# Rotary embedding of a second attention block: partner rows by VectorE from SBUF in place of a permutation product on TensorE

## The diff under test

The columns of queries and keys are laid out so that the partners of a rotation are 32 partitions apart, in the weights, the gains and the tables alike. ScalarE multiplies by the learned gain as it copies a tile out of PSUM. VectorE then rotates the tile before it is normalised: four multiplications, each of 32 partitions with the sine written 32 partitions away, one of the whole tile with the cosine, and a sum; the sums of the heads' squares are still taken from the tile as it left PSUM. Later VectorE multiplies the rotated tile by the spread reciprocals. The ten products with the permutation matrix, the matrix, and the waits about them are gone. The variance now stands behind the rotation of five tiles in VectorE's order.

```diff
@@ TensorE
                 for t in range(5):
                     if t >= 2:
-                        pe.wait_ge(qn_ready, qn_n.now())
+                        pe.wait_ge(fin_done, fin_n.now() + t + 2)
                     q_spread(t)
-                    if t >= 1:
-                        pe.wait_ge(qn_ready, qn_n.next())
-                        if t >= 3:
-                            pe.wait_ge(fin_done, fin_n.now() + t + 1)
-                        nc.tensor.matmul(ps[4 + (t - 1) % 2][:], perm16, qk2[:, t - 1, :],
-                                         start=True, stop=True).then_inc(post_done, 1)
                     unit(t % 2, DC, h_hi, h_lo)
-                pe.wait_ge(qn_ready, qn_n.next())
-                pe.wait_ge(fin_done, fin_n.now() + 6)
-                nc.tensor.matmul(ps[4][:], perm16, qk2[:, 4, :], start=True, stop=True).then_inc(post_done, 1)
                 for t in range(5, 8):
                     unit(t % 2, DC, h_hi, h_lo)
@@ ScalarE
                 for t, bank in enumerate((2, 3, 0, 1, 0)):
                     act.wait_ge(unit_done[t % 2], ud_n[t % 2].next())
-                    nc.scalar.activation(qk2[:, t, :], ps[bank][:], ACT.Copy)
+                    if t == 0:
+                        act.wait_ge(gains_ready, lay + 1)
+                    gain = qg8[:] if t < 4 else v2_all[:, lay, 41:42]
+                    nc.scalar.activation(qk2[:, t, :], ps[bank][:], ACT.Copy, scale=gain).then_inc(qk_evicted, 1)
                     nc.scalar.activation(sqt[:, t, :], ps[bank][:], ACT.Square).then_inc(bank_free[t % 2], 1)
@@ VectorE
                 vec, mod = v2_all[:, lay, :], mod_all[:, lay, :]
                 first, second = slice(0, NQB), slice(NQB, 2 * NQB)
+                nc.vector.tensor_scalar(qg8[:], vec[:, 40:41], HD_SCALE, None, ALU.mult).then_inc(gains_ready, 1)
...
-                step(nc.vector.tensor_scalar(qg8[:], vec[:, 40:41], HD_SCALE, None, ALU.mult))
                 if lay > 0:
                     sq_n.next(DC)
+
+                for t in range(5):
+                    dve.wait_ge(qk_evicted, qk_n.next())
+                    straight, crossed = tmp[0], tmp[1]
+                    for quarter in range(4):
+                        src = slice(32 * quarter, 32 * quarter + 32)
+                        dst = slice(32 * (quarter ^ 1), 32 * (quarter ^ 1) + 32)
+                        nc.vector.tensor_tensor(crossed[dst, :], qk2[src, t, :], rope[src, 1, :], ALU.mult)
+                    step(nc.vector.tensor_tensor(straight, qk2[:, t, :], rope[:, 0, :], ALU.mult))
+                    step(nc.vector.tensor_tensor(qk2[:, t, :], straight, crossed, ALU.add))
 
                 dve.wait_ge(nsum_done, nsum_n.next())
                 variance(6, 40, 0, HD, EPS).then_inc(var_ready, 1)
...
                         dve.wait_ge(qb_done, qb_n.next())
-                        nc.vector.scalar_tensor_tensor(out=qk2[:, t, :], in0=qk2[:, t, :],
-                                                       scalar=qg8[:] if t < 4 else vec[:, 41:42], in1=ps[2 + t % 2][:],
-                                                       op0=ALU.mult, op1=ALU.mult).then_inc(qn_ready, 1)
+                        nc.vector.tensor_tensor(qk2[:, t, :], ps[2 + t % 2][:], qk2[:, t, :], ALU.mult).then_inc(fin_done, 1)
                     if t >= 1:
-                        dve.wait_ge(post_done, post_n.next())
-                        tile = qk2[:, t - 1, :]
-                        nc.vector.tensor_tensor(tmp[t % 2], ps[4 + (t - 1) % 2][:], rope[:, 1, :], ALU.mult)
-                        step(nc.vector.tensor_tensor(tile, tile, rope[:, 0, :], ALU.mult))
-                        nc.vector.tensor_tensor(tile, tile, tmp[t % 2], ALU.add).then_inc(fin_done, 1)
-                    if t >= 2:
-                        q_rest(t - 2)
-                q_rest(4)
+                        q_rest(t - 1)
```

More of the change, by code:

```diff
@@ L211, in build @@
         k_rest = [at("k_rest0", [P, T], places[10], F32R), at("k_rest1", [P, T], tab_at, F32R)]
-        cst = own("cst", [P, 2 * P + 4])
-        ident, perm16 = cst[:, 0:P], cst[:, P:2 * P]
-        ones, headsel = cst[:, 2 * P:2 * P + 1], cst[:, 2 * P + 2:2 * P + 4]
+        cst = own("cst", [P, P + 4])
+        ident = cst[:, 0:P]
+        ones, headsel = cst[:, P:P + 1], cst[:, P + 2:P + 4]
         v1_all = own("v1_all", [P, DEPTH + 1, N_V1])
@@ L322, in build @@
         mod_ready = sem("mod_ready")
-        qn_ready = sem("qn_ready")
+        qk_evicted = sem("qk_evicted")
+        gains_ready = sem("gains_ready")
         qhi_ready = sem("qhi_ready")
@@ L603, in _ @@
             pr_n, mg_n, kv_n, bs_n, kz_n, rb_n = Count(), Count(), Count(), Count(), Count(), Count()
-            qn_n, qs_n, chu_n, dft_n, fou_n, y2_n, ex_n = Count(), Count(), Count(), Count(), Count(), Count(), Count()
+            qs_n, chu_n, dft_n, fou_n, y2_n, ex_n = Count(), Count(), Count(), Count(), Count(), Count()
             rd_n, odd_n, va_n, pb_n, pnorm_n = Count(), Count(), Count(), Count(1), Count()
@@ L1970, in _ @@
             scales = mod_all[:, :, DC:3 * DC]
-            mean_n, far_n = Count(), Count()
+            mean_n, far_n, qk_n = Count(), Count(), Count()
             for lay in range(DEPTH):
@@ L2200, in tables @@
         parts.append((np.cos(a).T.astype(f), np.sin(a).T.astype(f)))
-    rope_2 = np.stack([np.tile(np.concatenate([c for c, _ in parts for _ in range(2)]), (2, 1)),
-                       np.tile(np.concatenate([q for _, s in parts for q in (-s, s)]), (2, 1))], 1)
+    cos_rc, sin_rc = (np.concatenate([part[k] for part in parts]) for k in range(2))
+    rope_2 = np.stack([np.tile(cos_rc, (4, 1)), np.tile(np.concatenate([sin_rc, -sin_rc]), (2, 1))], 1)
     i = np.arange(P)
@@ L2220, in tables @@
         index.append(np.where(ok, dr * 31 + dc, (2 * ROWS - 1) * 31))
-    perm16 = np.eye(P, dtype=f)[np.arange(P) ^ 16]
     tail = np.zeros((P, 4), f)
@@ L2225, in tables @@
     tail[HD:, 3] = 1
-    cst = np.concatenate([np.eye(P, dtype=f), perm16, tail], 1)
+    cst = np.concatenate([np.eye(P, dtype=f), tail], 1)
     a = 2 * np.pi * (np.outer(np.arange(T), np.arange(T)) % T) / T
@@ L2279 @@
     head_pairs = np.concatenate([np.r_[HD * i:HD * i + HD, HD * (i + 4):HD * (i + 4) + HD] for i in range(4)])
-    in2 = [head_pairs[P * i:P * i + P] for i in range(4)] + blocks(512, 2)
+    turned = np.arange(HD).reshape(2, 2, HD // 4).transpose(1, 0, 2).ravel()
+    both = np.concatenate([turned, HD + turned])
+    in2 = [head_pairs[P * i:P * i + P][both] for i in range(4)] + [512 + both] + blocks(512 + P, 1)
     in2 += blocks(2304, 2) + blocks(1280, 2) + blocks(1792, 2) + blocks(1536, 2)
@@ L2287 @@
     conv = a["conv_w_2"].reshape(DEPTH, 3, 2, P).transpose(3, 0, 2, 1).reshape(P, DEPTH, 6)
-    two = [np.tile(a[k], (1, 2)).T[:, :, None] for k in ("q_gain_2", "k_gain_2")]
+    two = [np.tile(a[k], (1, 2))[:, both].T[:, :, None] for k in ("q_gain_2", "k_gain_2")]
     arrays = dict(
```

## What the kernel has to compute

```python
def _rms_norm(x, gain):
    xf = x.astype(jnp.float32)
    y = xf * lax.rsqrt(jnp.mean(xf * xf, axis=-1, keepdims=True) + RMS_EPS)
    return (y * gain.astype(jnp.float32)).astype(x.dtype)

def _rope_half(x, ang):
    cos = jnp.cos(ang)[:, None, :].astype(x.dtype)
    sin = jnp.sin(ang)[:, None, :].astype(x.dtype)
    x1, x2 = jnp.split(x, 2, axis=-1)
    return jnp.concatenate([x1 * cos - x2 * sin, x2 * cos + x1 * sin], axis=-1)

def _axial_rope(x, row_ang, col_ang):
    xr, xc = jnp.split(x, 2, axis=-1)
    return jnp.concatenate([_rope_half(xr, row_ang), _rope_half(xc, col_ang)], axis=-1)

def second_block(...):
    ...
        proj = h @ w_in[l]
        q, k, v, g_a, cu, cb, cc, g_c, fu, g_f = jnp.split(proj, split_idx, axis=-1)

        q = _axial_rope(_rms_norm(q.reshape(b, s, N_Q_HEADS, HEAD_DIM), q_gain[l]), row_ang, col_ang)
        k = _axial_rope(_rms_norm(k.reshape(b, s, N_KV_HEADS, HEAD_DIM), k_gain[l]), row_ang, col_ang)
```

## Where the time went without the edit

| | |
|---|---|
| time, median of 3 runs | 2511.77 us (2511.51 to 2513.76) |
| time of the profiled execution | 2515.51 us |
| span of the profiled execution | 2513.4 us |
| TensorE products busy (PE) | 2468.5 us, 98% of the span |
| TensorE weight loads busy (PEld) | 1993.0 us, 79% |
| GpSimd busy (POOL) | 1993.4 us, 79% |
| VectorE busy (DVE) | 1131.3 us, 45% |
| ScalarE busy (ACT) | 669.4 us, 27% |
| chain of waits that ended last | PE 92%, DVE 3%, issue 2%, ACT 2% |

### One profiled run, no edit

One profiled execution on the slowest core, in us unless ns is written; L12 is line 12 of the kernel. 1 busy time (PEld: TensorE's weight loads), 2 busy tenths in 40 slices (PEclk: granted clock), 3 DMA queues, 4 the chain that ended last, 5 costly groups with the idle time before them and its releaser, 6 DMA issues.

```text
span 2513.4 us, 37780 instructions
## 1 busy us (share of the span) xinstructions
PE 2468.5 (98%) x12858; PEld 1993.0 (79%) x12858; DVE 1131.3 (45%) x1653; ACT 669.4 (27%) x1314; POOL 1993.4 (79%) x1605
## 2 busy tenths in 40 slices
PE   9999999999999999999999999999999999999998
PEld 7776777888888887777787888888888887778776
DVE  5657453235312225647625333422214529660775
ACT  4445232112201013526305111210002214331251
POOL 7788656889989899878873888998989677658755
PEclk9999999999999999999999999999999899999998
DMA  4233322332333232323421333323233221113201
GB/s 155 84 117 112 133 70 62 97 98 92 94 98 100 93 96 89 101 92 110 160 76 45 97 91 94 99 93 100 92 100 99 65 86 66 42 36 93 78 33 67
DMA packets 65522, 226.63 MB, mean 90 GB/s; under 512 B 7552, under 2 KB 14208, under 8 KB 64896
## 3 DMA queue, kind: packets, MB, share of 16 engines
q1 hardware_dynamic: 63824, 221.19, 28.0%
q10 hardware_dynamic: 1584, 3.93, 0.4%
HBM read 222.99 MB, written 2.10 MB: 90 GB/s over the span
## 4 chain that ended last, share of the span: by engine, by line
PE 92%; DVE 3%; issue 2%; ACT 2%; DMA 0%; POOL 0%; DVEq 0%; SPq 0%; ACTq 0%; POOLq 0%
PE ps L621 24%; PE ps L623 24%; PE ps L622 24%; PE ps L772 4%; PE ps L739 3%; PE ps L950 2%; PE ps L675 1%; PE ps L997 1%; PE ps L750 1%; PE ps L894 1%; PE ps L683 1%; PE ps L863 1%; PE ps L1063 1%; PE ps L1221 1%; PE ps L1209 1%
## 5 line engine op out<-in xcount | busy, mean ns | idle before, releaser
L493 POOL TENSOR_TENSOR whi<-raw,one 128x512 fp32r<-128x512 f32 (+1 forms) x700 | 763.1, 1090 | 378.7 <-PE ps L623 322.9
L496 POOL TENSOR_TENSOR wlo<-raw,whi 128x512 fp32r<-128x512 f32 (+1 forms) x700 | 942.6, 1347 | 54.8
L621 PE MATMUL ps<-h,whi 128*128 128x512 f32 (+1 forms) x1952 | 770.4, 395 | 10.5 <-POOL wlo L496 5.0
L623 PE MATMUL ps<-h,wlo 128*128 128x512 f32 (+1 forms) x1952 | 760.8, 390 | 0.0
L622 PE MATMUL ps<-h,whi 128*128 128x512 f32 (+1 forms) x1952 | 760.4, 390 | 0.0
L621 PEld LDWEIGHTS ps<-h,whi 128*128 128x128 f32 (+1 forms) x1952 | 366.1, 188 | 91.8 <-issue 10.9
L622 PEld LDWEIGHTS ps<-h,whi 128*128 128x128 f32 (+1 forms) x1952 | 366.2, 188 | 77.9 <-issue 2.4
L623 PEld LDWEIGHTS ps<-h,wlo 128*128 128x128 f32 (+1 forms) x1952 | 365.8, 187 | 78.2
L621 PE MATMUL ps<-y,whi 128*128 128x512 f32 x608 | 238.5, 392 | 0.6 <-DVE y L1953 0.6
L623 PE MATMUL ps<-y,wlo 128*128 128x512 f32 x608 | 236.6, 389 | 0.0
L622 PE MATMUL ps<-y,whi 128*128 128x512 f32 x608 | 236.6, 389 | 0.0
(11 more groups left out here) (324 smaller groups left out, 3222.7 us busy)
## 6 DMA issues: line engine op xcount, KB each, us to landing
raw<-w SPq DMA_DIRECT2D x120, 512.0 KB, 3.5
raw<-w_abc SPq DMA_DIRECT2D x68, 512.0 KB, 3.5
raw<-w_ada SPq DMA_DIRECT2D x48, 512.0 KB, 3.5
raw<-w_gate SPq DMA_DIRECT2D x48, 512.0 KB, 3.5
raw<-w_in SPq DMA_DIRECT2D x44, 512.0 KB, 3.5
raw<-w_pac SPq DMA_DIRECT2D x16, 512.0 KB, 3.6
raw<-w_o SPq DMA_DIRECT2D x16, 512.0 KB, 3.5
raw<-w_out SPq DMA_DIRECT2D x16, 512.0 KB, 3.5
```

The source lines that it names most:

```text
L493: pool.tensor_tensor(whi[:, s, r], raw[:, s, r], one[:, 0:1].to_broadcast([P, cols // 2]), ALU.mult).then_inc(hi_made, 1)
L496: pool.tensor_tensor(wlo[:, s, r], raw[:, s, r], whi[:, s, r].bitcast(F32), ALU.subtract).then_inc(made, 1)
L621: nc.tensor.matmul(out, whi[:, s, w], moving[:, c, :], start=(c == 0), stop=False)
L623: last = nc.tensor.matmul(out, wlo[:, s, w], moving[:, c, :], start=False, stop=(c == n - 1))
```

## Expected

The prediction took TensorE, 98% busy, to set the pace: stalls of 8.5 and 6.5 us lose 15 us against 9.8 us won from ten products, +5 us, so 2517 us, between 2508 and 2524.

## Timing with the edit

Run time went up by 0.9%.

The changed kernel takes 2535.49 us (median of 4 runs, 2533.29 to 2537.92) against 2512.49 us before (median of 4 runs): ratio 1.009, 95% interval 1.0078 to 1.0101. It is slower by 23 us, and the time lies above the forecast range. The profiled execution spans 2533.5 us, 20.1 us more than the one before.

What follows compares the result with a forecast made beforehand.

Steps and rivals of the forecast that it cites:

- forecast range: Whole kernel: 2517 us predicted, between 2508 and 2524; faster 0.17, same 0.31, slower 0.52.
- right sign and mechanism: Whole kernel: slower, +5 us, chance 0.52; late variance delays ScalarE's root and the copies freeing banks, so TensorE stalls.
- A permutation product costs TensorE 0.98 us, ten give back 9.8 us.: TensorE, five products in each layer: removing them gives back about 9.8 us, at about 0.98 us each.
- An operation of two SBUF operands takes 1.45 us beside GpSimd, 43 us for 30.: VectorE's rotation, 30 operations in each layer ahead of the variance: 1.45 us each while GpSimd runs, 43 us together.
- The variance may slip by 4.9 us, and TensorE then stalls, by 8.5 and 6.5 us.: VectorE's variance of the heads: about 4.9 us of slack, then stalls of about 8.5 us (layer 0) and 6.5 (layer 1).
- the deadline: TensorE takes the bank again at 2299.30; with 1.1 us for root and copy, the variance may slip about 4.9 us.
- relief: Layer 0's stall: when TensorE stops, GpSimd soon does too, shortening VectorE's tail; included in the 8.5 us.
- Nothing was put down for the clock.: TensorE's stalls in both layers: 8.5 and 6.5 us were forecast, with no term for the clock.
- The rival: From the experiments, no chance given: VectorE slows GpSimd's split, 6.3 us a unit against TensorE's 5.44; 2515 us or more.

## Review

### Why the prediction was wrong: right sign and mechanism, costs too small

The main cause: VectorE reached the variance of the heads 15.7 us later in layer 0 (2031.03 for 2015.37 us), ScalarE stood at its root until then, and the copies that free TensorE's two banks stood behind the root in ScalarE's order; TensorE waited 10.95 and 10.13 us. With the root moved behind four of those copies, and VectorE exactly as late, the kernel took 2506.05 us; with VectorE's variance moved up instead and ScalarE left alone, 2505.19 us. Beside them the kernel before took 2515.19 us. Either end of the link, taken away alone, turns a loss of 23 us into a gain of 9 to 10.

Step by step:

- *A permutation product costs TensorE 0.98 us, ten give back 9.8 us.* It is 8.9 us: from ScalarE's copy of unit 13 of the projection, the last ahead of the products, to the seventh of the eight evictions that follow, a layer took 4.43 us less, 0.89 us a product. The price had been read from two neighbouring distances, 7.57 and 6.59 us, and the 6.59 us was that of the first of these eight evictions alone; without products the next four stand 6.68 to 6.69 us apart, and 7.57 less 6.69 is 0.88 us.
- *An operation of two SBUF operands takes 1.45 us beside GpSimd, 43 us for 30.* Nearly: 44.6 us in layer 0 (1986.38 to 2031.03) and 46.6 us in layer 1 (2273.23 to 2319.84). GpSimd's two halves of a split rose from 1.04 and 1.29 us to 1.49 and 1.62 us with them, so it was hardly ever still. The last two operations in layer 0, after GpSimd had stopped, took 0.69 us each. The kernel before showed the higher price already: VectorE's operation right behind the one of 1.40 us took 1.66 us beside GpSimd (2084.99 us), and the two average 1.53 us, 46 us for 30.
- *The variance may slip by 4.9 us, and TensorE then stalls, by 8.5 and 6.5 us.* The mechanism and the deadline were right, but the sizes too small: 10.95 and 10.13 us, 6.1 us more in all. The operations took 1.6 and 3.6 us longer than 43 us, and the 8.5 us already had some 0.7 us of relief in it, from GpSimd falling silent with TensorE. That relief came only for two operations in layer 0 and for none in layer 1, since GpSimd went on splitting units into its two buffers (until 2029.0 and 2319.3 us).
- *Nothing was put down for the clock.* This was the term left out. TensorE's granted clock was 0.50 after each wait, and its products stood 0.43 us apart for 3.9 to 5.2 us: nine of them in layer 0, twelve in layer 1, at about 0.2 us more each, 1.8 and 2.5 us. A stalled unit's cost is thus the wait and the slow start: 12.98 us and 12.80 us by the distance of ScalarE's copies, in place of 8.5 and 6.5. Of the 10.8 us by which the two stalls exceeded the forecast, 6.1 us are waits and 4.3 us the clock. The page "TensorE: Matmul & The Clock Gate" of the Trainium skill, section "Part 1: The HAM clock gate", states that the throttled clock is the default state and that activity releases it; the trace agrees, with 0.50 behind 10.95 us of idleness and 1.00 later.
- *Not foreseen either:* 3.16 us more between the layers (161.24 us against 158.08), where the granted clock dipped to 0.56 in a stretch in which it had been 0.76. The kernel without the rotation has the same 161.24 us there and no stall, and its profiled execution is the slowest of its runs; the two kernels that rotate without a stall took 158.32 and 156.88 us. So this is not shown to belong to the stall.

The sum as it was: 12.98 + 12.80 of stalls, less 8.86 for the products, and 3.16 between the layers, 20.1 us between the profiled spans. The medians stand 23 us apart, with an interval of 19.6 to 25.4 us; stalls less products are 16.9 us of it. What makes up the rest, 3 us in the profiled pair and about 6 us in the medians, stays open.

The rival, that VectorE starves TensorE by slowing GpSimd's split, has a true part. GpSimd needs 6.28 us a unit under VectorE's load (four operations, one every 1.57 us), TensorE 5.44 us. With the root moved behind the copies and the rotation left as it was, this showed as one unit of 6.00 us in layer 0 and one of 6.05 us in layer 1, in place of 5.44 us: about half a microsecond a layer. So it is not what made the kernel slower.

### What to carry to other kernels

Before work is moved into an engine's idle time, look at what stands behind it in that engine's order and follow each result to whoever waits for it in order: here a root of 0.24 us held up the copies that free the banks. Put the short result that another engine waits for ahead of the long work, or let the waiting engine do its urgent copies first; either gave the whole gain here (2506.05 and 2505.19 us against 2515.19). Price a stall of TensorE with its slow restart, here 1.8 and 2.5 us, and VectorE's work from SBUF beside GpSimd by a row in which GpSimd was running, here 1.57 us an operation and not 0.69.

### What the runs showed of the hardware

VectorE's and GpSimd's operations alternated one to one when both worked from SBUF. GpSimd in the kernel with the root behind the copies, first under VectorE's load and then after it:

```profile
2028.02 1.50 POOL L494 TENSOR_TENSOR whi<-raw,one 128x512 fp32r<-128x512 f32 x1
2029.59 1.62 POOL L497 TENSOR_TENSOR wlo<-raw,whi 128x512 fp32r<-128x512 f32 x1
...
2034.04 1.03 POOL L494 TENSOR_TENSOR whi<-raw,one 128x512 fp32r<-128x512 f32 x1
2035.16 1.29 POOL L497 TENSOR_TENSOR wlo<-raw,whi 128x512 fp32r<-128x512 f32 x1
```

Under load an operation begins every 1.57 us, on GpSimd as on VectorE (four take 6.25 us). Alone, VectorE's takes 0.69 us and GpSimd's two 1.03 and 1.29 us.

The page "SBUF — State Buffer" of the Trainium skill, section "Who interferes with whom", states that a VectorE instruction with two SBUF inputs contends with a GpSimd instruction that reads SBUF. The trace agrees: 0.69 us became 1.43 to 1.67 us on VectorE, 1.03 and 1.29 us became 1.50 and 1.62 us on GpSimd. One after the other, a pair would take about 0.69 + 1.16 = 1.85 us, where 1.16 us is the mean of GpSimd's two; the pairs took 1.57 us, so some 0.28 us of the two overlaps. Which part that is, no run here shows.

A rotation operation of 32 partitions took as long as one of 128; both have 512 elements along the free axis. Under load it was 6.25 us for four of 32 partitions against 1.43 to 1.67 us for one of 128, and with GpSimd still the first operation of layer 0, of 32 partitions, took 0.68 us (at 1986.38), against 0.69 us for one of 128. Four quarter multiplications cost as much as four whole ones, two thirds of the rotation.
